# The last block's weighted sum of v rows, two slots at a time on four 64x64 tiles of TensorE

## The edit

In the last block alone, the slots are taken in pairs. The matrix with the diagonal is block-diagonal in halves of 64, so each slot needs only its upper-left and lower-right 64x64 part. The two parts of two slots go to four different 64x64 tiles of the array: slot n's top rows to the top partitions of `VB`, its low rows to the low partitions of `SB`, slot n+1's top rows to the low partitions of `VB` and its low rows to the top partitions of `SB`. For two slots that makes eight matmuls of 64x64 weights by 512 columns where there were four of 128x128. The buffers of both slots come free together, after the last of the eight. The result then lies in four banks of PSUM in halves, which VectorE adds into `fsum` in SBUF by two copies and two additions; ScalarE's square sum reads `fsum` and waits for them.

```diff
+        fsum = T[:, 3072:4096]
...
+            act.wait_ge(halves.sem, 2)
+            sc.activation(cand[:, 0:D], fsum, ACT.Square, accum_out=stat[:, 3:4]).then_inc(frsum.sem, 1)
+            frsum.wait(act, NB - 1, 1)
+            root(3, D).then_inc(frms.sem, 1)
...
+            def two_slots(b, n):
+
+                dg.wait(pe, b, n + 2)
+                for m in (n, n + 1):
+                    pe.wait_ge(v_in[m % VR], 16 * (b * uses(VR, m % VR) + m // VR + 1))
+                top, low = slice(0, 64), slice(64, P)
+                for j in range(2):
+                    cols = slice(j * 512, (j + 1) * 512)
+                    for m, rows, dst, outs in ((n, top, VB, top), (n, low, SB, low),
+                                               (n + 1, top, VB, low), (n + 1, low, SB, top)):
+                        last = te.matmul(dst[outs, cols], diag[m % GR][rows, rows], v_ring[m % VR][rows, cols],
+                                         start=(n == 0), stop=(n == SLOTS - 2))
+                last.then_inc(vused.sem, 3 if n == SLOTS - 2 else 2)
...
-                    if kind != "u":
+                    if kind == "v" and plan_steps is FINAL:
+                        if n == 0:
+                            xfin.wait(pe, b, 0)
+                        if n % 2:
+                            two_slots(b, n - 1)
+                    elif kind != "u":
...
+            def finish_two(b):
+
+                vused.wait(vec, b, V_USED)
+                top, low = slice(0, 64), slice(64, P)
+                pert(ve.tensor_copy(fsum[top, :], VB[low, :]))
+                pert(ve.tensor_copy(fsum[low, :], SB[top, :]))
+                ve.tensor_tensor(fsum[top, :], fsum[top, :], VB[top, :], ALU.add).then_inc(halves.sem, 1)
+                ve.tensor_tensor(fsum[low, :], fsum[low, :], SB[low, :], ALU.add).then_inc(halves.sem, 1)
+                frms.wait(vec, b, 1)
+                pert(ve.reciprocal(stat[:, 3:4], stat[:, 3:4]))
+                pert(ve.scalar_tensor_tensor(out=fsum, in0=fsum, scalar=stat[:, 3:4], in1=P2,
+                                             op0=ALU.mult, op1=ALU.mult))
+                ve.tensor_tensor(x1c, x1c, fsum, ALU.add).then_inc(xfin.sem, 1)
```

More of the change, by code:

```diff
@@ L432, in hybrid_block @@
         frsum = sig("f_sumsq")
+        halves = sig("f_halves_summed")
         frms = sig("f_root")
@@ L818, in _ @@
             experts(NB - 1, FINAL, Weave(iter(())))
-            finish(NB - 1, 0)
+            act.wait_ge(halves.sem, 2)
+            sc.activation(cand[:, 0:D], fsum, ACT.Square, accum_out=stat[:, 3:4]).then_inc(frsum.sem, 1)
+            frsum.wait(act, NB - 1, 1)
+            root(3, D).then_inc(frms.sem, 1)
         @block.tensor
@@ L1464, in _ @@
             experts(NB - 1, FINAL, Weave(iter(())))
-            finish(NB - 1, 0)
+            finish_two(NB - 1)
 _INS = ['x', 'c', 'positions', 'w_ada', 'b_ada', 'pre_mix_g', 'post_mix_g', 'w_in', 'conv_w', 'conv_b', 'dt_bias',
```

## The program it belongs to

```python
def peer_ffn(h, w_q, sub_keys, u, v):
    def block(xb):                                    # 128 tokens
        ...                                           # eidx: 8 x 16 experts for each token, g: their gates
        u_sel = jnp.take(u, eidx, axis=0)
        act = jax.nn.gelu(jnp.einsum('thkd,td->thk', u_sel, xb).astype(jnp.float32), approximate=False) * g
        v_sel = jnp.take(v, eidx, axis=0)
        return jnp.einsum('thk,thkd->td', act.astype(v.dtype), v_sel)
...
    f = peer_ffn(h, peer_w_q[l], peer_sub_keys[l], peer_u[l], peer_v[l])
    x = x + g2 * rmsnorm(f, post_ffn_g[l])
```

## The kernel as it stood

| what | value |
|---|---|
| time, median of 3 runs | 4001.04 us (4000.04 to 4009.54) |
| span of the profiled execution | 4011.7 us |
| PE busy, share of the span | 3109.6 us, 78% |
| DVE | 2599.2 us, 65% |
| POOL | 2290.7 us, 57% |
| ACT | 865.7 us, 22% |
| v matmuls (L1049, PE), all 8 blocks | 2077.5 us, 4096 records of 128x512, mean 647 ns |
| v gathers (L625, POOL) | 1103.1 us, 1024 issues, 5.9 us from issue to landing |
| u gathers (L609, POOL) | 1159.6 us, 1024 issues, 6.2 us from issue to landing |
| chain that ended last | PE 40%, DMA 26%, issue 15%, DVE 9%, POOL 7%, ACT 3% |

### Profiler output for the unedited kernel

How to read it: one execution, slowest core, us unless ns; L and a number is a source line. 1 busy time by engine, 2 the same in 40 slices (tenths; PEclk the granted TensorE clock), 3 DMA queues, 4 the chain that set the end, 5 groups by cost and what they waited for, 6 DMA issues and landing times.

```text
span 4011.7 us, 36077 instructions
## 1 busy us (share of the span) xinstructions
PE 3109.6 (78%) x9452; PEld 1512.4 (38%) x9452; DVE 2599.2 (65%) x5223; ACT 865.7 (22%) x1840; POOL 2290.7 (57%) x2125
## 2 busy tenths in 40 slices
PE   8999506768777877888787878787887878786768
PEld 5667402423242323333443335232443334332222
DVE  2423378776777667868886887778686877614441
ACT  1111202212221222121312222132222222111111
POOL 1000027755676667665776567656676467657774
PEclk9999657889889987999799988999799978998999
DMA  7311339988998889988998889978898789889997
GB/s 271 137 68 58 116 126 348 356 293 290 330 364 315 295 317 349 325 292 285 320 342 312 278 319 350 320 276 296 289 342 315 262 309 333 303 292 337 372 380 268
DMA packets 326575, 1158.36 MB, mean 289 GB/s; under 512 B 36806, under 2 KB 46022, under 8 KB 324298
## 3 DMA queue, kind: packets, MB, share of 16 engines
q0 software_dynamic: 296416, 1078.63, 75.1%
q1 hardware_dynamic: 29930, 77.18, 5.3%
HBM read 1140.98 MB, written 14.68 MB: 288 GB/s over the span
## 4 chain that ended last, share of the span: by engine, by line
PE 40%; DMA 26%; issue 15%; DVE 9%; POOL 7%; ACT 3%; POOLq 0%; ACTq 0%; DVEq 0%; SPq 0%
DMA ring<-in_peer_v,idxv 21%; PE ps L1049 21%; DMA ring<-in_peer_u,idxu 5%; PE ps L883 5%; POOL ring L609 4%; PE ps L891 3%; PE ps L1028 3%; DVE ring L1418 2%; POOL ring L625 2%; PE ps L987 2%; PE ps L829 1%; PE ps L970 1%; PE ps L981 1%; PE ps L1016 1%; PE ps L847 1%
## 5 line engine op out<-in xcount | busy, mean ns | idle before, releaser
L1049 PE MATMUL ps<-ring,diag 128*128 128x512 f32 x4096 | 2077.5, 647 | 710.7 <-DMA ring<-in_peer_v,idxv 543.3
L1418 DVE CUSTOM_DVE_ANT_0 ring<-ring,HX 128x1024 f32<-128x1024 f32 x1024 | 1243.4, 1223 | 791.7 <-DMA ring<-in_peer_u,idxu 781.3
L625 POOL DMA_INDIRECT ring<-in_peer_v,idxv x1024 | 1103.1, 1077 | 778.0 <-PE ps L1049 530.1
L1049 PEld LDWEIGHTS ps<-ring,diag 128*128 128x128 f32 x4096 | 768.1, 202 | 1893.4 <-issue 1260.5
L609 POOL DMA_INDIRECT ring<-in_peer_u,idxu x1024 | 1159.6, 1132 | 356.9 <-issue 268.6
L806 ACT ACTIVATE diag<-ident,wgt 128x128 f32<-128x128 f32 x1024 | 392.2, 398 | 1409.1 <-PE ps L1049 1365.6
L883 PE MATMUL ps<-W,ring 128*128 128x512 f32 (+4 forms) x640 | 205.0, 478 | 1.8 <-ACT ring L660 1.8
L1265 DVE MAX8 mx<-W 128x8 f32<-128x1024 f32 (+1 forms) x192 | 201.5, 1049 | 5.4
L1268 DVE MATCH_REPLACE8 W<-mx,W 128x1024 f32<-128x1024 f32 (+1 forms) x192 | 197.9, 1031 | 0.0
L600 POOL COPY idxu<-idxn 128x128 uint32<-128x128 uint32 x8 | 3.4, 424 | 308.9 <-DVE gn L1379 284.4
L593 POOL DMA_DIRECT2D HX<-in_x x7 | 3.7, 532 | 257.4 <-DVE HX L1112 257.4
(11 more groups left out here) (243 smaller groups left out, 2180.8 us busy)
## 6 DMA issues: line engine op xcount, KB each, us to landing
ring<-in_w_ada SPq DMA_DIRECT2D x32, 512.0 KB, 4.6
ring<-in_peer_u,idxu POOLq DMA_INDIRECT x1024, 6.2
ring<-in_peer_v,idxv POOLq DMA_INDIRECT x1024, 5.9
spill<-ring SPq DMA_DIRECT2D x8, 1280.0 KB, 4.5
ring<-in_w_ada SPq DMA_DIRECT2D x8, 1024.0 KB, 6.3
W<-spill SPq DMA_DIRECT2D x16, 512.0 KB, 5.6
W<-in_w_in SPq DMA_DIRECT2D x3, 2048.0 KB, 14.7
W<-in_w_in SPq DMA_DIRECT2D x1, 4128.0 KB, 25.4
```

What stands on the lines that cost most here:

```text
L625: pool.indirect_dma_start(out=v_ring[r], out_offset=None, in_=peer_v[0], in_offset=bass.IndirectOffsetOnAxis(ap=idxv[:, n:n + 1], axis=0), ...
L1049: last = te.matmul(VB[:, j * 512:(j + 1) * 512], diag[n % GR], v_ring[r][:, j * 512:(j + 1) * 512], start=(n == 0), stop=(n == SLOTS - 1))
L1418: ve.tensor_tensor_reduce(u_ring[r], u_ring[r], h2c, 1.0, 0.0, ALU.mult, ALU.add, dots[:, n:n + 1]).then_inc(dot.sem, 1)
```

## Timing with the edit

The kernel now needs 2.2% more time.

The changed kernel takes 4093.38 us (median of 4 runs, 4090.92 to 4097.06), the kernel before 4000.54 us beside it (4 runs, 3995.62 to 4009.54): a ratio of 1.0224, 95% interval 1.0200 to 1.0249. It is 2.2% slower. The two profiled spans, 4092.1 and 4011.7 us, differ by 80.4 us, and this is where the difference can be placed. The medians differ by 92.8 us; the 12 us between the two figures lie between executions, as the profiled execution of the kernel before is a long one. A ratio is estimated from single runs made beside each other and is not exactly the quotient of the two medians given with it.

A forecast was written before the change was run, and what follows sets the result against it. Transfers were taken to bound the mixed stretch, and the loop through four buffers the tail as tightly as TensorE. The sum was 4001 + 27 (tail) + 22 (mixed stretch) + 5 (end) = 4055 us, range 4008 to 4105.

The forecast's parts named there:

- What bounds the block: Last block: transfers bound it while u and v gathers mix (DMA share 0.99, 377 GB/s); afterwards gather loop and TensorE bind equally.
- the mixed stretch: Last block, u and v gathers together: turn of 12.9 us at most against 11 us, 10 to 40 us more over 93 slots.
- the loop through the ring: V tail before the change: landing 5.4, matmuls 1.9, next issue 0.3 us, over four slots 1.9 us each, tight as TensorE.
- the tail: Last 35 v slots: loop grows to near 11 us for four slots, 2.7 us each, 27 us more.
- how the tiles overlap: V matmuls of a pair: only neighbouring tiles overlap, nine record times, about 4 us a pair, as before.
- My branch for full overlap: All four tiles overlap: pair 2 us, tail +10 us, mixed stretch stays with DMA, end costs 5: 4015 us; no separate chance.
- The end: After the last matmul: four more VectorE passes of about 1.2 us each, 5 us more.

## Review

### Why the prediction was right on the outcome and wrong in part of its working

**The main cause.** The changed kernel is slower because it takes the slots in pairs through a ring of four buffers: two gathers must have landed before TensorE starts, and two buffers come free only at the pair's end. With pairing alone, on the full array, the last block's v phase (first to last v matmul) went from 340.3 to 485.0 us, in part because TensorE's granted clock fell with it (to 0.77 and 0.75); with the 64x64 tiles alone, slot by slot, it was 322.4 us and the kernel's time unchanged (ratio 1.0003, 0.9965 to 1.0041); with both it was 413.1 us. Waiting for two alone made about 54 us of the difference between tiles without pairs and with them; freeing two at once on top of it made about 36 us. With eight buffers for the same pairs on the same tiles, the phase fell to 301.8 us and the kernel to 3982.51 us, against 4005.92 us for the kernel before beside it.

**What bounds the block: right in the main.** I forecast that transfers bound the mixed stretch (u and v gathers together; DMA share 0.99) and that the loop through the ring (gather, landing, matmuls, next gather) binds the tail (the last v slots alone) as tightly as TensorE. The tiles taken one slot at a time halved TensorE's work and left the loop alone, and the kernel gained nothing (the ratio of 1.0003): TensorE's busy time in the tail fell by 20.1 us, the tail by 2.5 us. So the loop bound the tail more tightly than TensorE did.

**Direction and size of the tail: right, by terms partly wrong.** I forecast 27 us more, 2.7 us a slot, from a turn of 4 + 0.3 + 1.25 + 5.4 us: the pair, the wait for its gather's issue, the first issue, the landing of the second. Measured were 25.0 us more, 2.64 us a slot, with a turn of 3.73 + 0.80 + 1.24 + 5.30 + 0.14 = 11.21 us in the chain of waits. The landing and the issue of 1.25 us held; the time from a free buffer to its gather's issue is 0.80 us, not 0.3. The kernel before shows it too: in its chain of waits the matmuls end at 3976.66, and the gather they release is issued at 3977.45, 0.79 us later.

**The step that failed: how the tiles overlap.** I took a pair to last about 4 us, since the two records of an f32 matmul were to follow each other on one tile and only neighbouring tiles were to overlap. In truth four tiles run side by side all the time: 16 records took 1.95 us at the full clock. Most pairs lasted 3.3 to 3.7 us in spite of that, because the granted clock was at its lower level much of the time (0.63 on the mean in the mixed stretch, where it had been 0.94): between 3690 and 3990 us TensorE waited 43 times for a v gather, 3.5 us on average. So my 4 us were nearly right by luck, by a wrong mechanism. My branch for full overlap, 4015 us, failed as well, as it kept the full clock and left the mixed stretch with the DMA. With filler matmuls that held the clock at 1.00 in the tail and 0.85 in the mixed stretch, the pairs still made the v phase 396.1 us and the kernel 4088.53 us: full overlap at a better clock doesn't rescue the pairing.

**The term that was mis-sized: the mixed stretch.** I gave it 22 us (10 to 40); it took 47.8 us, and this is most of the miss between 4055 and 4093.38 us. I had the turn of four slots at 12.9 us at most (4 + 0.3 + 2.5 + 6.1: the pair, the wait for the issue, the two issues with a u issue between, the landing) against 11 us for the transfers. That alone makes 44 us over 93 slots, of which I took half without a reason. Measured are 318.2 us for 92 slots, 13.8 us a turn, and the bytes fell from 378 to 317 GB/s. Three turns in the chain of waits last 13.82, 14.96 and 13.92 us: in them the gather is issued 0.8 us after the release (in one, 1.3), the second v gather follows 2.5 to 4.5 us after the first, as one or two u gathers stand between and one issue can take 1.8 us, and it lands after 5.6 to 7.1 us. GpSimd issues u and v gathers in one fixed order, so a v gather that waits for its buffer holds back the u gathers behind it. The tables of waits (engine, line, what it waited for: us in total, times, longest) show both sides. First the changed kernel between 3690 and 3990 us, then the kernel before between 3690 and 3935 us, then the pairs with eight buffers between 3690 and 3934 us, where `W` holds the four added buffers (two rows of each that compare, and TensorE's of the first):

```profile
DVE ring L1456 <- DMA ring<-in_peer_u,idxu: 180.4, 89, 4.0
PE ps L1054 <- DMA ring<-in_peer_v,idxv: 149.1, 43, 7.6
POOL ring L627 <- PE ps L1054: 43.9, 25, 3.9
...
DVE ring L1418 <- DMA ring<-in_peer_u,idxu: 129.8, 88, 2.5
POOL ring L625 <- PE ps L1049: 13.4, 30, 1.6
...
DVE ring L1460 <- DMA ring<-in_peer_u,idxu: 121.2, 91, 2.0
POOL W L631 <- PE ps L1058: 1.2, 4, 0.3
```

GpSimd stood 43.9 us before v gathers until TensorE freed their buffers, where it stood 13.4 us in the kernel before, and VectorE then waited 180.4 us in place of 129.8 us for u rows. With eight buffers for the same pairs, GpSimd's stand is down to 1.2 us, VectorE's wait to 121.2 us, and the transfers ran at 408 GB/s (DMA share 1.03). So the stand before v gathers is what left DMA engines idle; that the fixed order passes it on to the u gathers is read from these rows, as no run changed the order.

**The end: right.** Four more VectorE passes before the square sum were forecast at 5 us; they took 5.07 us.

### What to carry to other kernels

When a consumer is made faster by batching, write out the turn of its ring again: a batch of two out of four buffers lengthens it by the wait for the second arrival and by the late release of the first, and this cost 91 us here where the faster matmuls alone changed nothing. Batch only with a ring deep enough that the transfers hardly wait for a release: eight buffers turned the same pairs from 2.2% slower to 1.1% faster than before (ratio 0.9894, 0.9842 to 0.9945; the medians alone, 3982.51 against 4005.92 us, give 0.6%). And expect that TensorE, given half the work beside a bound transfer, may lose its clock, as it did here (0.94 to 0.62); count its time at the lower level before putting it into a loop.

### What the runs showed of the hardware

- Four 64x64 tiles of TensorE ran f32 matmuls fully side by side, both records of each: 16 records of 512 columns in 1.95 us, where 16 records of 128x128 took 7.46 us. Using the tiles slot by slot in place of the full array left the kernel's time unchanged (ratio 1.0003).
- With half the matmul work, TensorE's granted clock in the mixed stretch was 0.62 to 0.63, where it had been 0.94 (0.77 with eight buffers); the same 16 records then mostly took 3.3 to 3.7 us. Even the full-size matmuls fell to 0.75 in the tail when pairing put gaps of 4 us between their bursts.
- In the tail a gather of 512 KB lands 5.2 us after its issue (median) when gathers are issued at a steady pace and 5.3 us when two by two.
- GpSimd issued a waiting gather 0.8 us after TensorE had freed its buffer; ScalarE, released by the same event, began 0.08 us after it, 0.7 us earlier than GpSimd (in the changed kernel TensorE ended at 4041.58, ScalarE began at 4041.66 and GpSimd at 4042.38).
